# Block-wise waits in four first tiles and a different deal of side work in two attentions of a fused two-block transformer kernel

### Which function is being tuned?

```python
def first_block(x, mem, ...):
    xn = rmsnorm(h, norm_mix_g[l])
    q_a, k_a, v_a, q_b, f_b, i_b, og_b, g_a, g_b = split_cols(xn @ w_in[l])
    y_a = moba_attention(q_a, k_a, v_a, positions) @ w_br_attn[l]
    y_b = hgrn2(q_b, f_b, i_b, og_b, lb_all[l], hgrn_norm_g[l]) @ w_br_hgrn[l]
    merged = jax.nn.sigmoid(g_a) * y_a + jax.nn.sigmoid(g_b) * y_b
    h = h + merged @ w_out[l]
    h = h + memory_cross_attention(rmsnorm(h, norm_x_g[l]), ..., wq_x[l], wkv_x[l], wo_x[l])
    gu = rmsnorm(h, norm_ffn_g[l]) @ w_ffn_in[l]
    h = h + (jax.nn.silu(gu[..., :FFN_HIDDEN]) * gu[..., FFN_HIDDEN:]) @ w_ffn_out[l]
    return rmsnorm(h, final_norm_g)

def second_block(x, c, ctx, ...):        # two layers, 256 more context tokens beside x in the first
    ...
        h = rms_norm(x, pre_g[i]) * (1.0 + scale) + shift
        hc = rms_norm(xc, pre_g[i]) * (1.0 + cscale) + cshift
        # layer 0: differential attention, 8 heads; layer 1: grouped attention, 8 query and 2 key heads
        #   q = rms_norm(q), k = rms_norm(k), rope, softmax over 512 keys, (o * silu(z)) @ w_out
        x = x + gate * rms_norm(y, post_g[i])
```

### What was edited?

1. In the first tile of br_attn, w_out, wo_x and ffn_out PE waits ahead of block kk for that block of the operand alone; ahead of it there is no more wait for the whole operand.
2. Late differential attention: the application of the norm of head h-2 comes ahead of the k projection and not after it.
3. Late grouped attention: the key's second head is normed and rotated in the first fill; scores wait for their own key head; gating is cut into a tanh on ACT in part 1 and the products on DVE in the next part 0; a step "begin" now makes ACT and DVE split as far ahead as a whole projection does; an "ahead" step comes before the first head and one before the last values leave.
4. Sums of squares behind three tiles side by side (w_out0, first half, and w_out1) come one or more tiles later.

```diff
--- before.py
+++ after.py
@@ -394,7 +394,7 @@
         def ada_turn(g):
             steps.append(("adaturn", {"g": g}))
 
-        def attention(new_units, fill, fill_first=False):
+        def attention(new_units, fill, fill_first=False, ahead=False):
 
 
             todo = []
@@ -436,6 +436,8 @@
                     steps.append(("values_out", prev))
                 prev = cb
             steps.append(("values", prev))
+            if ahead:
+                steps.append(("ahead", {}))
             steps.append(("values_out", prev))
 
         pvs = []
@@ -841,6 +843,8 @@
             nxt = h + 1
             if part == 0 and nxt < DA_HEADS:
                 rope_2(Q2, nxt)
+                if h >= 2:
+                    sub_apply(h - 2)
                 wide_2("k_2", nxt, K2)
                 rope_2(K2, nxt)
                 roped_2.append(n_rope[0])
@@ -853,7 +857,7 @@
                 wide_2("q_2", nxt + 1, Q2)
             elif len(z_early) < DA_HEADS:
                 gate_early(len(z_early))
-            if part == 0 and h >= 2:
+            if part == 0 and nxt == DA_HEADS:
                 sub_apply(h - 2)
 
         attention([c for h in range(DA_HEADS) for c in head_da(h)], fill_da)
@@ -884,7 +888,8 @@
             lin_step("w_out0", t, DT, True, operand(ZH[:, :, half], ZL[:, :, half]), T, ("act", Y2[:, :, half]))
             if t == 0:
                 steps[-1][1]["gates"] = st * DT
-            own_sums()
+            if st or t > 2:
+                own_sums()
             own_sq(NY[st], t, Y2[:, t, half], ("g", n_lin[0] - 1))
 
         def add_y(st, k):
@@ -955,7 +960,6 @@
             late = {"sq": lin_sq[0], "N": k_norms[t], "t": None}
 
         def k_ready(t):
-            bc_step(k_norms[t])
             n_res[0] += 1
             steps.append(("headn", {"N": k_norms[t], "dst": KB[:, t, :], "gain": None, "res_n": n_res[0],
                                     "g": lin_of["k_3", t]}))
@@ -966,13 +970,14 @@
             lin_step("v_3", 0, DT, False, W3, 2 * T, ("tok", VB, 0, None), "split", part)
             if part == 0:
                 finish(late)
-            k_ready(part)
+                bc_step(k_norms[0])
+                k_ready(0)
 
         def head_gq(h):
             kv_ = h // (GQ_HEADS // GQ_KV)
             made = []
             for part in range(2):
-                u = {"segs": [(0, 512, None)], "scale": GQ_HD ** -0.5, "need_g": stage_last["v_3"], "need_rope": roped_3[kv_],
+                u = {"segs": [(0, 512, None)], "scale": GQ_HD ** -0.5, "need_g": stage_last["v_3"], "need_key": kv_,
                      "rt": rt[:, q_norms[h]["n"], part:part + 1],
                      "mm": [(0, 512, QB[:, h, part * 128:part * 128 + 128], KB[:, kv_, :], True, True)]}
                 pv = []
@@ -987,35 +992,57 @@
         fills_3, held = [0], []
         heads_gq = len(groups)
 
-        def gate_3(t):
+        tanhs = []
+
+        def tanh_3(t):
             n_z[0] += 1
             rot_uses.append(("z", n_z[0]))
-            steps.append(("zgate", {"t": t, "z": n_z[0], "slot": len(rot_uses) - 1, "g": lin_of["z_3", t], "w": T,
-                                    "silu": n_z[0], "raw": ZB, "O": QB, "H": BH, "L": BL, "heads": heads_gq + t + 1}))
+            tanhs.append({"t": t, "z": n_z[0], "slot": len(rot_uses) - 1, "g": lin_of["z_3", t], "w": T,
+                          "silu": n_z[0], "raw": ZB, "O": QB, "H": BH, "L": BL, "heads": heads_gq + t + 1})
+            steps.append(("ztanh", tanhs[-1]))
+
+        def gate_3(t):
+            steps.append(("zgated", tanhs[t]))
 
         def fill_gq():
             t, part = divmod(fills_3[0], 2)
             fills_3[0] += 1
-            if part == 1 and t >= 1:
-                gate_3(t - 1)
             if part == 0:
+                if t >= 2:
+                    gate_3(t - 2)
                 lin_step("z_3", t, DT, True, W3x, T, ("act", ZB))
                 held.append(steps.pop())
                 steps.append(("begin", held[0][1]))
+                if t == 0:
+                    bc_step(k_norms[1])
             else:
+                if t >= 1:
+                    tanh_3(t - 1)
+                else:
+                    k_ready(1)
                 steps.append(held.pop())
-
-        unit_gq, bc_gq = len(units), n_bc[0]
-        attention([c for h in range(GQ_HEADS) for c in head_gq(h)], fill_gq, True)
+                if t == GQ_HEADS - 1:
+                    gate_3(t - 1)
+
+        unit_gq, bc_gq = len(units), NQ[1]["r"] + 1
         steps.append(("ahead", {}))
+        attention([c for h in range(GQ_HEADS) for c in head_gq(h)], fill_gq, True, True)
+        tanh_3(7)
         gate_3(7)
-        NZ = new_norm(D, T)
+        NZ, z_sums = new_norm(D, T), []
         for t in range(8):
             lin_step("w_out1", t, DT, True, operand(BH, BL), T, ("act", YB))
             if t == 0:
                 steps[-1][1]["gates"] = 2 * DT
-            sq_step(NZ, t, YB[:, t, :], DT, ("g", n_lin[0] - 1), "late")
+            z_sums.append(new_sq(NZ, t, YB[:, t, :], T // P, DT))
+            z_sums[-1]["after"] = ("g", n_lin[0] - 1)
+            steps.append(("sqa", z_sums[-1]))
+            for _ in range(2 if t > 2 else 0):
+                if len(z_sums) > 1:
+                    steps.append(("sqmm", z_sums.pop(0)))
         together("w_out1", range(3))
+        NZ["late"] = z_sums.pop()
+        assert not z_sums
         rt_step(NZ)
         bc_step(NZ)
         for k in range(DT):
@@ -1162,12 +1189,6 @@
                 if g >= NLIN:
                     pe.wait_ge(lin_out[g % NLIN], g // NLIN)
 
-                if s["stage"] in ("br_attn", "wo_x"):
-                    pe.wait_ge(heads_out, s["groups"])
-                if s["stage"] == "w_out":
-                    after_lin(pe, stage_last["br_hgrn"])
-                if s["stage"] == "ffn_out":
-                    after_lin(pe, stage_last["up"])
                 op, W = s["op"], s["w"]
                 H, L, wide = op["H"], op["L"], op["wide"]
                 new = op["ops"] is not None and op not in seen_op
@@ -1198,6 +1219,15 @@
                             pe.wait_ge(op_ready, op["ops"][kk])
                         if "gates" in s:
                             pe.wait_ge(gate_used, s["gates"] + kk + 1)
+                        if s["t"] == 0:
+                            if s["stage"] == "br_attn":
+                                pe.wait_ge(heads_out, kk + 1)
+                            elif s["stage"] == "w_out":
+                                after_lin(pe, lin_of["br_hgrn", kk])
+                            elif s["stage"] == "wo_x":
+                                pe.wait_ge(heads_out, att_a_groups + kk // 2 + 1)
+                            elif s["stage"] == "ffn_out":
+                                after_lin(pe, lin_of["up", kk])
                         nc.tensor.matmul(bank[:, 0:W], wh, moving(H, kk), start=first, stop=False)
                         nc.tensor.matmul(bank[:, 0:W], wh, moving(L, kk), start=False, stop=False)
                         last = nc.tensor.matmul(bank[:, 0:W], wl, moving(H, kk), start=False, stop=final)
@@ -1329,6 +1359,8 @@
                     pe.wait_ge(rstd_ready, bc_gq)
                 if "head" in u:
                     pe.wait_ge(roped, roped_2[u["head"]])
+                elif "need_key" in u:
+                    pe.wait_ge(roped, roped_3[u["need_key"]])
                 elif "need_rope" in u:
                     pe.wait_ge(roped, u["need_rope"])
                 if "need_q" in u:
@@ -1662,7 +1694,7 @@
 
             do = {"sines": sines, "small": small, "lin": linear, "sq": sq, "sqa": sq, "gain": gain, "shift": shift, "score_exp": score,
                   "transp": transp, "rope": rope, "gates": gates_, "hvalues": hvalues,
-                  "silu_c": silu_c_, "carry": carry, "adaout": adaout, "zgate": zgate, "evac": silu}
+                  "silu_c": silu_c_, "carry": carry, "adaout": adaout, "zgate": zgate, "ztanh": zgate, "evac": silu}
             pos = stream = 0
             for kind, s in steps:
                 if kind == "lin":
@@ -1672,6 +1704,8 @@
                         stream = tile["i"] + 1
                 elif kind == "ahead":
                     split(pos + LOOK, stream)
+                elif kind == "begin":
+                    split(pos + LOOK, s["pieces"][0]["i"])
                 elif s.get("first"):
                     pass
                 else:
@@ -2096,7 +2130,7 @@
             do = {"angles": angles, "small": small, "small2": small2, "lin": linear, "rt": rt_, "bc": bc, "cosr": cosr, "gain": gain, "shift": shift,
                   "post": post, "final": final, "headn": headn, "hgate": hgate, "hpre": hpre, "score_exp": score, "pscale": prob,
                   "values_out": values, "rope": rope, "hprep": hprep, "fmix": fmix, "hform": hform, "htake": htake, "evac": evacuate,
-                  "adaturn": adaput, "zgate": zgate}
```

(1 more changed line is left out.)

### What did one profiled run look like?

One profiled execution on the slowest core, in us unless ns is written; L12 is line 12 of the kernel. 1 busy time (PEld: TensorE's weight loads), 2 busy tenths in 40 slices (PEclk: granted clock), 3 DMA queues, 4 the chain that ended last, 5 costly groups with the idle time before them and its releaser, 6 DMA issues. The chain is left out here.

```text
span 1308.4 us, 22894 instructions
## 1 busy us (share of the span) xinstructions
PE 1213.7 (93%) x8638; PEld 1093.9 (84%) x8638; DVE 807.9 (62%) x1600; ACT 586.9 (45%) x1074; POOL 82.1 (6%) x91
## 2 busy tenths in 40 slices
PE   5989999989998898999999989999999989899986
PEld 5988899979998897988899888788777779888776
DVE  4766645557977755566565544655656667675763
ACT  4664444444222343533343444555554545564543
POOL 1320000002231000000000000000000000002000
PEclk9999999989998999999999999999999989889998
DMA  7444444433333352477885671222111124322110
GB/s 269 166 157 147 138 152 146 146 113 114 115 96 113 129 198 70 138 255 283 286 295 208 234 276 56 75 65 65 50 65 49 62 68 149 109 81 70 62 47 33
DMA packets 48061, 175.04 MB, mean 134 GB/s; under 512 B 5392, under 2 KB 5520, under 8 KB 47568
## 3 DMA queue, kind: packets, MB, share of 16 engines
q1 hardware_dynamic: 47088, 168.92, 38.0%
q0 software_dynamic: 864, 4.65, 1.0%
HBM read 172.50 MB, written 1.05 MB: 133 GB/s over the span
## 5 line engine op out<-in xcount | busy, mean ns | idle before, releaser
L1707 DVE TENSOR_TENSOR w_lo<-w_raw,w_hi 128x1024 fp32r<-128x1024 f32 (+1 forms) x272 | 331.1, 1224 | 205.2 <-ACT w_hi L1497 161.3
L1497 ACT CAST w_hi<-w_raw 128x1024 fp32r<-128x1024 f32 (+1 forms) x272 | 274.9, 1035 | 79.6 <-PE lin L1203 49.2
L1201 PE MATMUL lin<-XH,w_hi 128*128 128x256 f32 x448 | 130.6, 292 | 13.7 <-DVE w_lo L1707 13.7
L1202 PE MATMUL lin<-XL,w_hi 128*128 128x256 f32 x448 | 128.3, 286 | 0.0
L1203 PE MATMUL lin<-XH,w_lo 128*128 128x256 f32 x448 | 128.3, 286 | 0.0
L1201 PE MATMUL lin<-NH,w_hi 128*128 128x256 f32 x416 | 120.4, 290 | 1.3 <-DVE NL L1859 1.3
L1202 PE MATMUL lin<-NL,w_hi 128*128 128x256 f32 x416 | 117.6, 283 | 0.0
L1203 PE MATMUL lin<-NH,w_lo 128*128 128x256 f32 x416 | 117.5, 283 | 0.0
L1638 ACT ACTIVATE probs<-score,stat 128x512 f32<-128x512 f32 (+1 forms) x88 | 52.9, 606 | 115.4 <-DVE stat L1985 85.6
L1201 PEld LDWEIGHTS lin<-XH,w_hi 128*128 128x128 f32 x448 | 87.5, 195 | 16.5 <-ACT w_hi L1497 13.1
L1201 PEld LDWEIGHTS lin<-NH,w_hi 128*128 128x128 f32 x416 | 79.6, 191 | 14.4 <-issue 12.6
(11 more groups left out here) (378 smaller groups left out, 3194.3 us busy)
## 6 DMA issues: line engine op xcount, KB each, us to landing
w_raw<-in_ada SPq DMA_DIRECT2D x48, 512.0 KB, 5.4
w_raw<-in_w_out SPq DMA_DIRECT2D x32, 512.0 KB, 3.3
w_raw<-in_gate SPq DMA_DIRECT2D x22, 512.0 KB, 6.0
w_raw<-in_up SPq DMA_DIRECT2D x22, 512.0 KB, 3.7
w_raw<-in_ffn_out SPq DMA_DIRECT2D x16, 512.0 KB, 3.9
w_raw<-in_q SPq DMA_DIRECT2D x16, 512.0 KB, 3.6
w_raw<-in_z SPq DMA_DIRECT2D x16, 512.0 KB, 3.3
w_raw<-in_k SPq DMA_DIRECT2D x10, 512.0 KB, 3.4
```

The source lines that it names most:

```text
L1201: nc.tensor.matmul(bank[:, 0:W], wh, moving(H, kk), start=first, stop=False)
L1202: nc.tensor.matmul(bank[:, 0:W], wh, moving(L, kk), start=False, stop=False)
L1497: scal.copy(w_hi[:, i % HL, 0:n], raw[:, tile["i"] % RAW, 0:n]).then_inc(w_hi_ready, 1)
L1707: vec.tensor_sub(w_lo[:, i % HL, 0:n], raw[:, tile["i"] % RAW, 0:n], w_hi[:, i % HL, 0:n].bitcast(F32)).then_inc(w_lo_ready, 1)
```

### How fast was the old version?

| | before |
|---|---|
| median of 3 (lowest to highest) | 1305.79 us (1302.62 to 1307.68) |
| profiled execution, its span | 1310.22 us, 1308.4 us |
| PE busy | 1213.7 us, 93% |
| PEld, DVE, ACT, POOL busy | 84%, 62%, 45%, 6% |
| mean granted TensorE clock | 0.969 of full speed |
| high part of a weight tile on ACT, low part on DVE | 1035 ns, 1224 ns, 272 each |
| first and last of the 64 blocks of w_out start at | 447.2 and 472.6 us |
| late grouped attention, its output stage, the end | from about 1190 us, from about 1268 us, 1308.4 us |

### What was predicted before the run?

PE was taken to bound the kernel, busy 1213.7 of 1308.4 us. Block-wise waits 5.3, grouped attention 4 and the rest 0.5 us sum to 9.8, taken as 8: 1297.8 us, range 1291 to 1304.

### Faster or slower?

Faster: a run takes 1.5% less time than it did.

| | before | after |
|---|---|---|
| median (lowest to highest) | 1305.79 us (1302.62 to 1307.68) | 1285.08 us (1285.0 to 1286.79) |
| ratio, 95% interval | | 0.9845 (0.9819 to 0.9871) |
| span of the profiled execution | 1308.4 us | 1285.0 us |
| PE busy, PE idle (span less busy) | 1213.7, 94.7 us | 1204.6, 80.4 us |
| mean granted TensorE clock | 0.969 | 0.976 |

The kernel is 20.7 us faster; forecast were 8 us. Of the 23.4 us between the two profiled spans, 14.3 us are idle time of PE and 9.1 us are busy time, though both traces have the same 8638 matmuls: the matmuls themselves ran faster.

What follows compares the result with a forecast made beforehand.

Steps and rivals of the forecast that it cites:

- the wait of br_attn: Block-wise waits, first tile of br_attn: the prediction counted nothing for it.
- The block-wise waits, forecast 5.3 us: First tiles of w_out, wo_x, ffn_out: seven blocks (2.8 us) run before the last is needed; about 5.3 us off the path.
- The late grouped attention, forecast 4 us: Late grouped attention and its output stage: earlier weight splits, new deal of work and less standing at the head give 4 us.
- The two terms of the 4 us: Late grouped attention: earlier weight splits take the output stage's 1.8 us wait; the new deal perhaps a third of 6.7 us.
- The rival of the forecast: Grouped attention: 1.22 us DVE split ahead of row maxima costs 9.6 us, about 1310 us; slower by over 0.5%: 0.07.
- The differential attention and the later sums, forecast 0.5 us together: Differential attention and later sums of squares: PE already stands hardly at all there; about 0.5 us together.
- The clock, forecast "perhaps a little": PE's clock: the change can win back idle time and perhaps a little clock; no microseconds in the sum.
- The discount, from 9.8 us to 8: Whole sum: some of the 9.8 us comes back as the next wait, so 8 us is taken.

### Why was the prediction right in its direction and too small?

The main cause of the 20.7 us: PE bounds this kernel, and the change took 14 us of short waits off it. The traces show it (94.7 us idle before, 80.4 us after), and so does span times mean granted clock, the time that an execution would have had at full clock, which fell by 14.2 us. The other 6 us are half clock that the faster kernel has less of. By parts, each put alone into the kernel before: block-wise waits 8.2 us, the grouped attention 4.9 us, the earlier norm in the differential attention 4.6 us, the later sums nothing measurable.

The forecast of 8 us missed 12.7 us. Half of that is the clock, put at zero (6.1 us); the rest are waits: the differential attention, put at next to nothing, the wait of br_attn, put at nothing, and the 1.8 us taken off the sum.

Step by step:

- **The block-wise waits, forecast 5.3 us: right mechanism, a bit small.** The forecast was that seven blocks of 0.40 us can run while the last one is made, so that 0.7 to 1 us of w_out's 3.5 us wait and nothing of those of wo_x (1.7 us) and ffn_out (1.1 us) stays. The trace has 0.8 us left at w_out and 0.0 at the two others. The term left out is br_attn, put at nothing: among the waits under "issue" of the kernel before was a third one of 1.0 us, and it went too. That makes 6.6 us by the traces.
- **The late grouped attention, forecast 4 us: right.** Alone it gave 4.9 us in time and 3.7 us by span times clock. The wait for transposed probabilities fell from 4.3 to 1.1 us and the output stage's wait for a weight tile from 1.8 to 0.6 us. The two terms of the 4 us were off against each other, so the sum is part luck: 1.2 us of the weight tile's wait went and not 1.8, and 3.3 us of the 6.7 of waits for probabilities and not 2.2. The rival of the forecast, that a weight split on DVE ahead of the row maxima costs 0.6 us in each part and brings the kernel to 1310 us, didn't come: PE idles 3.9 us in this attention where it idled 8.7.
- **The differential attention and the later sums, forecast 0.5 us together: this step failed.** It rested on PE standing "hardly at all" there. By shares of busy time per 50 us that looks so (96 to 100% between 800 and 1050 us), but the waits of that stretch held 5.2 us for the exponentials of the scores, and half of it hung on the order of DVE: the norm of an older head, 1.4 us of work for which everything was ready, stood behind a rotation that waits for the k projection, and ahead of the row maxima. Put ahead of the projection it runs in time in which DVE stood idle, and four stalls of PE fell from 0.85 to 0.23 us each. That took 2.5 us of waits away, and the kernel with this alone was 4.6 us faster (interval 1.7 to 6.1 us by the ratio). The kernel with the later sums alone showed no change (ratio 1.0001, 0.9983 to 1.0019) and the same 94.7 us of idle time. In the whole change they are worth 1.4 us in the two output stages at the same clock.
- **The clock, forecast "perhaps a little" and put at zero in the sum: this step failed too, and by the most.** PE's mean granted clock is 0.972 before and 0.976 after over 9 and 5 executions that ran side by side, worth 6.1 us (give or take 3 by their scatter). Alone, the block-wise waits had 2.3 us less of it, the earlier norm 2.5, the grouped attention 0.7 and the sums 0.1, of which only the first is clear of the scatter. Part of it goes with the stalls of the differential attention: 3.4 us at 1.2 GHz followed one of the four stalls of 0.85 us in each of the four kernels with the old order, and none followed in the four profiles with stalls of 0.23 us. Why it was one of four isn't shown. Part of it is chance: behind br_attn the clock of the kernel before was 0.88 in its profile, and a kernel with the same wait and the same 2.66 us idle ahead of it had 1.00. How the 6.1 us divide was not settled. The Trainium skill, page "TensorE: Matmul & The Clock Gate", section "Terms", prices throttled time at its length times (1 - K/N), that is, half of it at 1.2 GHz. These runs come near it: of the 25 executions of the kernel before, that with clock 0.978 took 1299.4 us and the three with 0.969 took 1309.8 us in the mean, 10.4 us for 24 us more of half clock, where half would be 12. The Trainium skill, same page, section "What's actually happening", calls the number of slow matmuls at a start run-variable for one and the same kernel. No run here counts those; what varied here is the half clock of the whole span, and the time of one kernel by 11 us with it.
- **The discount, from 9.8 us to 8, for what comes back as the next wait: mis-sized.** The wait that came new, 1.0 us of the first score for the copy of VB, took the place of one of 0.8 us for a reciprocal root. PE's idle time fell by 14.3 us net, more than the undiscounted sum.

The sum of 9.8 us should have been 14.2 us by the waits and 20 us with the clock. What the prediction had right is that PE's short waits are what the change wins and that they add up: in the profiles the four parts alone take 14.2 us of idle time away and the whole 14.3.

### What carries over to other kernels?

Where one engine is busy over 90% and a change wins its short waits, list the waits of every stretch that the change touches, those put down to "issue" too, before a stretch is called full: shares of busy time over 50 us hid 5.2 us of waits in five pieces. Look for work on a side engine that is ready early but stands behind an instruction that waits, ahead of what the bounding engine needs; here it fitted into time in which DVE stood idle. Split each time by its own clock (span times mean granted clock) before differences of a few microseconds are read: it brought 25 executions of one kernel that lay 11.2 us apart to within 2.9 us. And compare the idle time of the bounding engine: two profiles of the kernel after agreed in it to 0.2 us.

### What was not expected of the hardware?

A 0.85 us stall of PE, with PE busy 19.15 of the 20 us around it, was followed by 3.4 us at 1.2 GHz, while three more of the same length in the same kernel were not; and 2.66 us idle in 11 us elsewhere went without any in one kernel and with 0.88 of full clock in another. And executions of one unchanged kernel on one chip spread by 11.2 us (1299.4 to 1310.56 us) as their mean clock went from 0.978 to 0.969.
